# Odd units of value pages are issued from the scalar engine's queue in place of the GpSimd queue

## The chip, the cores and the metric

The kernel runs on one core of a Trainium2 chip. The core has five instruction streams that run side by side and meet only at semaphores: TensorE (PE, matrix products), VectorE (DVE), ScalarE (ACT), GpSimd (POOL) and SyncE (SP). Each has a sequencer that takes its instructions strictly in the order of the program; a DMA is started by such an instruction and then runs on the core's 16 DMA engines. The metric is the device time in microseconds (us) of one execution. The kernel before takes 1351.96 us in the median of three runs (1349.56 to 1352.51).

## The reference, cut to what matters

One inference step of a hybrid decoder layer, for a prompt group of 272 positions (16 meta tokens and 256) and a sample group of 8 sequences with 4 new positions each:

```python
q, k, v, iq, ik, iw, p = split_proj(x, w_in)          # one input projection feeds two mixers
a = attend(q, k, v, iq, ik, iw)                       # A: sparse attention, top-k keys by an indexer
m = einsum(pooled(p), w_pool) * pool_scale            # B: trailing means of 2, 4, 8, 16 positions
mix = einsum(concatenate([a, m]), w_out)
x = layer_norm(ALPHA * x + mix)
f = conv_ffn(x, w_up, conv_w, w_down)                 # gated MLP with a causal conv of width 3
x = layer_norm(ALPHA * x + f)
```

For the sample group the keys and values lie in a paged cache of 2048 positions a sequence. A page table (128 entries) says which physical page holds which 128 positions:

```python
k_sel = cache_k[phys, off]
v_sel = cache_v[phys, off]                            # p = softmax over the chosen keys
o = einsum('bqgrk,bqkgd->bqgrd', p, v_sel)
```

The kernel does not gather single rows: it multiplies whole pages of values with probabilities that are zero where a key was not chosen. All 128 value pages (256 KB each, 32 MB) are therefore read.

## The kernel before, in words

Everything is written out by hand for each engine, with semaphores; no scheduler changes an order. Weights come in chunks of 512 KB. For chunk n, SP loads `raw` (a ring of three), ACT rounds it to `w_hi` (`hi(n)`, line 1048), DVE takes the rest `w_lo` (`lo(n)`, line 1393), and PE multiplies (`chunk`, lines 466 to 468, three products for each tile). SP may load chunk n when `lo(n - 3)` is done.

The change lies in the stage from about 285 to 403 us of the profile. There PE works through the half of the output projection that belongs to the pooling mixer (chunks 58 to 73, `m_chunk`), and between these chunks it does the sample group's values and the prompt group's attention. Two tables set the order, and every engine's program walks them in the same way:

- `TURN`, five turns. In turn i PE transposes two blocks of the sample group's probabilities into PSUM (`probs_turn`, line 771), and ACT and DVE copy one block each into `p_tok` (`keep_probs`, lines 1196 and 1693). Then come chunk 58 + i, a transpose of v (`value_turn`) and two units of values (`sample_apply`, line 799).
- `FILL`, 24 fills, three for each of the prompt's eight heads. Between them PE does a head's scores (line 714), DVE the sums and maxima (line 1723), ACT the exponentials (line 1248), DVE the scaling (line 1730), and PE turns the result (line 727). After every second head PE applies the probabilities and ACT copies `a_hi` (line 1260). A fill holds a chunk, or a unit, or both.

A unit is four value pages: 32 units, four for each sequence. `load_value_unit` (line 321) reads four page numbers from the table in SBUF into registers (`page_numbers`, line 286: a TENSOR_LOAD and, for each number, register work with a bounds assertion), and starts four DMAs of 256 KB (line 333). Units 0 and 1 go into free slots of the key ring, the others into a ring of four slots, so that unit u may be loaded when unit u - 4 has been used (`v_used`, counted by PE after each unit). Unit 3 also waits for the output of the pooling state (`windowed`, `p_out`), and units 3 and 5 for the end of chunk 57 (`chunk_used` at 58).

Before the change SP issues the even units and POOL the odd ones (lines 995 and 996). POOL has no other work in this stage. ACT issues no DMA after its six constant tables at the start (line 1056); in the turns and fills it does `keep_probs`, `hi`, `keep_v`, `keep_sample` (line 1210, it empties a sequence's sum after its fourth unit) and the prompt's exponentials.

Of the kernel before, what the change touches and what calls it, by code (L numbers as in the profile page):

```python
# [97 lines left out]
def layer(nc, xT, w_iq, w_ik, w_in, w_out, w_up, w_down, kT_cache, v_cache, ik_cache, pages,  # L98
# [121 lines left out]
    with ExitStack() as ctx:  # L220
# [63 lines left out]
        def page_numbers(engine, first):  # L284

            return nc.values_load_multi_w_load_instructions(pt_sb[0:1, first:first + UNIT], engines=[engine],  # L286
                                                            min_val=0, max_val=NPHYS - 1)[1]
# [22 lines left out]
        def value_slot(u, i):  # L310

            if u < 2:
                return k_ring[:, KR // 2 + UNIT * u + i, :]
            slot = UNIT * ((u - 2) % 4) + i
            return v_ring_p[:, slot, :] if slot < VP else v_ring_x[:, slot - VP, :]

        def value_landed(u):

            return v_first[u] if u < 2 else v_in[(u - 2) % 4]

        def load_value_unit(eng, kind, u):

            if u < 2:
                eng.wait_ge(k_used, 31 + u)
            if u in (2, 3):
                eng.wait_ge(windowed, 8)
                eng.wait_ge(p_out, 16)
            if 3 <= u < 6:
                eng.wait_ge(chunk_used, MO)
            if u >= 6:  # L330
                eng.wait_ge(v_used, u - 3)
            for i, r in enumerate(page_numbers(kind, UNIT * u)):
                eng.dma_start(value_slot(u, i),
                              v_cache[bass.ds(r, 1)].rearrange("a p n -> p (a n)")).then_inc(value_landed(u), 16)
# [629 lines left out]
        @block.gpsimd  # L964
        def _(pool):
            PL = mybir.EngineType.Pool
            pool.memset(ones[:], 1.0).then_inc(preset, 1)
            pool.memset(tiny[:], EPS).then_inc(preset, 1)
            pool.memset(sc[:], NEG).then_inc(preset, 1)
            pool.memset(cand[:], 2.0).then_inc(preset, 1)  # L970
            pool.memset(tally[:].bitcast(f32), 0.0).then_inc(preset, 1)
            pool.memset(q_pad[:], 0.0).then_inc(preset, 1)
            pool.memset(p_score[:, 0:64], 0.0).then_inc(preset, 1)
            pool.wait_ge(pages_in, 16)
            pool.wait_ge(x_high, 1)
            for g, b in [(0, b) for b in range(DB)] + [(1, 0), (1, 1), (1, 2)]:
                for j in range(1 if (g, b) == (1, 2) else 2):
                    for i, r in enumerate(page_numbers(PL, NPG * b + 8 * j + 4 * g)):
                        pool.dma_start((ik_a, ik_b)[g][64 * j:64 * j + 64, b, i, :],
                                       ik_cache[bass.ds(r, 1)].rearrange("a p n -> p (a n)")).then_inc(ik_in[2 * g], 16)  # L980
            pool.wait_ge(p_acc, IH)
            pool.wait_ge(preset, 7)
            for i, (t0, n, keys, col) in enumerate(PQ):
                view = p_score[0:n, col:col + keys]
                pool.affine_select(out=view, in_=view, pattern=[[-1, keys]], compare_op=ALU.is_ge,
                                   fill=NEG if i else -FAR, base=t0, channel_multiplier=1).then_inc(p_causal, 1)

            pool.wait_ge(ctx_in, 16)
            pool.wait_ge(p_raw, IH)
            pool.wait_ge(iq_packed, 4)  # L990
            pool.memset(p_ext[:, :, 0:CTX], 0.0).then_inc(state_put, 1)
            pool.tensor_copy(p_ext[:, :, PS0:P_EXT].rearrange("p m (b w) -> p m b w", w=CTX + DQ)[:, :, :, 0:CTX],
                             p_state[:].rearrange("p m (b w) -> p m b w", w=CTX + DQ)[:, :, :, 0:CTX]).then_inc(state_put, 1)

            for u in range(1, 32, 2):
                load_value_unit(pool, PL, u)

            def centre(z, tmp, blocks, round_):

                pool.wait_ge(mean_kept, round_ + 1)  # L1000
                for k in blocks:
                    pool.tensor_tensor(z[:, k], z[:, k], tmp[:, 0], ALU.subtract).then_inc(centred, 1)  # L1002

            centre(z1[:, :, M0:T], ln_a, CENTRE[0], 0)
            pool.wait_ge(x1_lo, KB)
            pool.wait_ge(rows_out, 32)
            pool.wait_ge(v_out, 16)
            pool.wait_ge(p_out, 16)
            for i in range(NUP):

                for a in range(2):
                    if i:
                        pool.wait_ge(conv_v, i * 4)
                    pool.wait_ge(conv_in, 32)
                    src = c_state[:, 2 * i + FB * a:2 * i + FB * a + 2, 0:16].rearrange("p j (b w) -> p j b w", w=2)
                    dst = u_ext[:, 2 * a:2 * a + 2, PT:PT + 6 * DB].rearrange("p j (b w) -> p j b w", w=6)
                    pool.tensor_copy(dst[:, :, :, 0:2], src).then_inc(ctx_put, 1)  # L1017

                flat = c_state[:].rearrange("p j w -> p (j w)")
                for a in range(2):  # L1020
                    pool.wait_ge(g_free, i * 4 + (4 * SL_UP + 2 * a + 2))
                    pool.wait_ge(ctx_put, i * 2 + 2)
                    dst = flat[:, i * 36 + 18 * FB * a:i * 36 + 18 * FB * a + 36].rearrange("p (j b w) -> p j b w", b=9, w=2)
                    src = u_ext[:, 2 * a:2 * a + 2, PT - 2:PT + 52].rearrange("p j (b w) -> p j b w", w=6)
                    pool.tensor_copy(dst, src[:, :, :, 0:2]).then_inc(tail_put, 1)  # L1025

            pool.wait_ge(h_split, 2 * NUP)
            pool.wait_ge(tail_put, 2 * NUP)
            for k in range(KB):
                pool.tensor_tensor(z2[:, k], x_hi[:, k, META:T].bitcast(f32), x_lo[:, k, META:T].bitcast(f32),  # L1030
                                   ALU.add).then_inc(residual, 1)
            centre(z2, ln_b, CENTRE[1], 1)
# [3 lines left out]
        def _(act):  # L1036
# [155 lines left out]
            def keep_probs(k):  # L1192
                act.wait_ge(pt_t, k + 1)
                if k == 0:
                    act.wait_ge(chunk_used, MO)
                act.activation(p_tok[:, k // 4, :, k % 4 * 4:k % 4 * 4 + 4].rearrange("p b g (m q) -> p b (g m) q", q=DQ),
                               A[:, k % 2, :].rearrange("p (x b q) -> p b x q", b=4, q=DQ),
                               ACT.Copy).then_inc(pt_act, 1)

            def keep_new(g):  # L1200
                act.wait_ge(on_done, g + 1)
                act.activation(o_new[:, g, :], A[:, 1, :], ACT.Copy).then_inc(on_kept, 1)

            def keep_sample(b):
                act.wait_ge(v_used, 4 * (b + 1))
                if b == 0:
                    act.wait_ge(pt_t, 4)
                if b >= 2:
                    act.wait_ge(o_read, b - 1 + (b - 2) // 4)
                act.activation(o_sb[:, b % 2, :], A[:, 2, :], ACT.Copy).then_inc(o_kept, 1)  # L1210

            def keep_mix(g):
# [2 lines left out]
                act.activation(o_mix[:, g, :], A[:, 3, 128 * g:128 * g + 128], ACT.Copy,  # L1215
                               scale=stat[:, 16 + g:17 + g]).then_inc(mix_kept, 1)

            for i, (f, units) in enumerate(TURN):
                if i < 4:
                    keep_probs(2 * i)  # L1220
                if i == 4:
                    keep_new(0)
                hi(f + 2)
                if i < 3:
                    keep_v(i)
                if i == 3:
                    act.wait_ge(pn_t, 1)
                    act.activation(p_new[0:TS].rearrange("p g t -> p (g t)"), A[0:TS, 0, 0:256], ACT.Copy).then_inc(pn_kept, 1)
                if i == 4:
                    keep_new(1)  # L1230
                for w in units:
                    if w % 4 == 3:
                        keep_sample(w // 4)

            def fill(i):
                f, units = FILL[i]
                if f is not None:
                    hi(f + 2)
                if i and 15 in FILL[i - 1][1]:
                    keep_mix(0)  # L1240
                for w in units:
                    if w % 4 == 3:
                        keep_sample(w // 4)

            for n in range(NH):
                act.wait_ge(pa_m, n + 1)
# [765 lines left out]
```

## Time and profile before

| | |
|---|---|
| median of three runs | 1351.96 us |
| the profiled execution, its own time | 1351.73 us |
| its span, first to last instruction | 1350.1 us |
| mean granted TensorE clock | 0.992 |
| PE busy | 1307.5 us, 97% of the span |
| DVE, ACT, POOL busy | 767.4, 597.8, 172.9 us |
| moved by DMA | 271.50 MB, of it 249.84 MB from SP's queue, 19.54 MB from POOL's |

The span is 1.6 us shorter than the execution's time; what lies around it is not in the trace. Busy matmuls are pipelined and their ends are modelled, so a busy PE is not a PE at its peak, and a wait of PE is best read from the gaps between its instructions. Times in a timeline are counted from the span's start.

### The profile page before, as it was taken

To read this page: it belongs to the slowest core of one execution; us is meant where nothing else is said; L and a number is where in the kernel's file an instruction comes from. 1 tells how busy PE (TensorE), PEld (TensorE's weight loads), DVE (VectorE), ACT (ScalarE), POOL (GpSimd) and SP (SyncE) were. 2 spreads that over 40 slices of the span, in tenths; PEclk is the share of its full clock that TensorE was granted. 3 is DMA by queue.
4 is the path that set the end of the run, shared out by engine and by line. 5 is a ranking of instruction groups with operands and counts; after the bars stand their busy time and mean duration, and the time that the engine had idled before them with its cause. 6 is when DMAs were issued, how large, how long until landed. Compare 5 with 4: busy or idle time off the path is not lost.

```text
span 1350.1 us, 25403 instructions
## 1 busy us (share of the span) xinstructions
PE 1307.5 (97%) x9748; PEld 1214.4 (90%) x9748; DVE 767.4 (57%) x1261; ACT 597.8 (44%) x964; POOL 172.9 (13%) x293
## 2 busy tenths in 40 slices
PE   9889999999999999999999999999999999999995
PEld 8868777776659899999999999999999999999994
DVE  5556877784436576556656655655655545443434
ACT  5243322343333476455445546445545433333434
POOL 5520000022220041001100100100100500000002
PEclk9989999999999999999999999999999999999998
DMA  8668799978986545655555655555555655555552
GB/s 269 188 191 298 235 355 372 324 279 318 348 321 217 153 130 166 174 170 157 171 162 155 176 165 156 173 171 158 163 168 170 184 167 160 161 164 158 170 156 71
DMA packets 98124, 271.50 MB, mean 201 GB/s; under 512 B 13097, under 2 KB 20338, under 8 KB 97874
## 3 DMA queue, kind: packets, MB, share of 16 engines
q1 hardware_dynamic: 89650, 249.84, 59.4%
q0 software_dynamic: 7808, 19.54, 4.1%
q8 instruction: 76, 1.25, 0.4%
q10 hardware_dynamic: 544, 0.50, 0.1%
q14 instruction: 46, 0.38, 0.1%
HBM read 264.66 MB, written 5.18 MB: 200 GB/s over the span
## 4 chain that ended last, share of the span: by engine, by line
PE 83%; SPq 5%; DVE 4%; DMA 3%; issue 3%; ACT 1%; POOLq 0%; ACTq 0%; DVEq 0%; POOL 0%
PE G L466 26%; PE G L467 25%; PE G L468 25%; SPq L292 2%; PE A L799 2%; SPq L286 1%; DMA raw<-in_w_in 1%; PE A L614 1%; DMA raw<-in_w_iq 1%; DVE w_lo L1393 1%; SPq L307 1%; DMA raw<-in_w_out 1%; SPq L359 1%; DMA v_ring_x<-in_v_cache 1%; ACT w_hi L1048 1%
## 5 line engine op out<-in xcount | busy, mean ns | idle before, releaser
L1393 DVE TENSOR_TENSOR w_lo<-raw,w_hi 128x1024 fp32r<-128x1024 f32 x354 | 435.3, 1230 | 441.1 <-ACT w_hi L1048 440.2
L1048 ACT ACTIVATE w_hi<-raw 128x1024 fp32r<-128x1024 f32 x354 | 373.9, 1056 | 551.2 <-PE G L468 444.0
L466 PE MATMUL G<-x_hi,w_hi 128*128 128x290 f32 (+1 forms) x1856 | 558.9, 301 | 14.5 <-DVE w_lo L1393 6.9
L467 PE MATMUL G<-x_lo,w_hi 128*128 128x290 f32 (+1 forms) x1856 | 552.8, 298 | 0.0
L468 PE MATMUL G<-x_hi,w_lo 128*128 128x290 f32 (+1 forms) x1856 | 549.6, 296 | 0.0
L466 PEld LDWEIGHTS G<-x_hi,w_hi 128*128 128x128 f32 x1856 | 350.1, 189 | 23.9 <-issue 14.6
L467 PEld LDWEIGHTS G<-x_lo,w_hi 128*128 128x128 f32 x1856 | 351.9, 190 | 0.2
L468 PEld LDWEIGHTS G<-x_hi,w_lo 128*128 128x128 f32 x1856 | 349.6, 188 | 0.0
L466 PE MATMUL G<-h_hi,w_hi 128*128 128x288 f32 x704 | 208.9, 297 | 0.0
L467 PE MATMUL G<-h_lo,w_hi 128*128 128x288 f32 x704 | 207.7, 295 | 0.0
L468 PE MATMUL G<-h_hi,w_lo 128*128 128x288 f32 x704 | 207.1, 294 | 0.0
L466 PEld LDWEIGHTS G<-h_hi,w_hi 128*128 128x128 f32 x704 | 131.9, 187 | 1.4 <-issue 1.4
L468 PEld LDWEIGHTS G<-h_hi,w_lo 128*128 128x128 f32 x704 | 132.6, 188 | 0.0
L467 PEld LDWEIGHTS G<-h_lo,w_hi 128*128 128x128 f32 x704 | 132.1, 188 | 0.1
L1852 DVE SCALAR_TENSOR_TENSOR conv<-u_ext,cp_sb,conv 128x304 f32<-128x304 f32 x176 | 90.3, 533 | 44.0 <-ACT conv L1344 40.9
L1025 POOL COPY c_state<-u_ext 128x36 f32<-128x36 f32 x44 | 11.5, 261 | 369.1 <-ACT u_ext L1332 368.9
L1017 POOL COPY u_ext<-c_state 128x32 f32<-128x32 f32 x44 | 39.4, 926 | 136.0 <-DVE conv L1852 118.5
L1344 ACT ACTIVATE conv<-u_ext,cp_sb 128x304 f32<-128x304 f32 x88 | 51.4, 636 | 0.0
L1002 POOL TENSOR_TENSOR z<-z,ln_b 128x288 f32<-128x288 f32 x10 | 8.7, 905 | 263.0 <-ACT ln_b L1298 263.0
L1331 ACT ACTIVATE u_ext<-G 128x258 f32<-128x258 f32 x88 | 33.6, 382 | 17.0 <-PE G L468 14.3
L466 PE MATMUL G<-a_hi,w_hi 128*128 128x290 f32 x128 | 38.6, 301 | 2.3 <-DVE z L1844 1.4
L466 PE MATMUL G<-m_hi,w_hi 128*128 128x290 f32 x128 | 40.3, 315 | 0.0
(298 smaller groups left out, 1134.5 us busy)
## 6 DMA issues: line engine op xcount, KB each, us to landing
raw<-in_w_up SPq DMA_DIRECT2D x176, 512.0 KB, 3.6
raw<-in_w_down SPq DMA_DIRECT2D x88, 512.0 KB, 3.6
k_ring<-in_kT_cache SPq DMA_DIRECT2D x128, 256.0 KB, 4.2
raw<-in_w_in SPq DMA_DIRECT2D x48, 512.0 KB, 5.6
raw<-in_w_out SPq DMA_DIRECT2D x32, 512.0 KB, 6.5
v_ring_x<-in_v_cache POOLq DMA_DIRECT2D x44, 256.0 KB, 6.3
v_ring_p<-in_v_cache SPq DMA_DIRECT2D x32, 256.0 KB, 4.8
v_ring_x<-in_v_cache SPq DMA_DIRECT2D x28, 256.0 KB, 4.1
```

What stands on the lines that cost most here:

```text
L286: return nc.values_load_multi_w_load_instructions(pt_sb[0:1, first:first + UNIT], engines=[engine], min_val=0, max_val=NPHYS - 1)[1]
L292: eng.dma_start(ik_b[64 * j:64 * j + 64, b, i, :], ik_cache[bass.ds(r, 1)].rearrange("a p n -> p (a n)")).then_inc(ik_in[1], 16)
L466: pe.matmul(out, hi, xh, start=start, stop=False)
L467: pe.matmul(out, hi, xl, start=False, stop=False)
L468: return pe.matmul(out, lo, xh, start=False, stop=stop)
L799: mm = pe.matmul(A[32 * i:32 * i + 32, 2, :], p_tok[:, b // 4, b % 4, UNIT * u + i, :], value_slot(w, i), start=u == 0, stop=u == 3)
L1017: pool.tensor_copy(dst[:, :, :, 0:2], src).then_inc(ctx_put, 1)
L1048: act.activation(w_hi[:, c, 0:width], raw[:, c, 0:width], ACT.Copy).then_inc(hi_done, 1)
L1331: act.activation(u_ext[:, j, 0:PT], G[:, j, 0:PT], ACT.Copy).then_inc(act_own, 1)
L1344: act.activation(conv[:, j, 0:UO], u_ext[:, j, 0:UO], ACT.Identity, scale=cp_sb[:, t, 0:1], bias=cp_sb[:, t, 3:4]).then_inc(conv_a, 1)
L1393: dve.tensor_tensor(w_lo[:, c, 0:width], raw[:, c, 0:width], w_hi[:, c, 0:width].bitcast(f32), ALU.subtract).then_inc(lo_done, 1)
L1852: return dve.scalar_tensor_tensor(out=conv[:, j, 0:UO], in0=u_ext[:, j, w:w + UO], scalar=cp_sb[:, t, w:w + 1], in1=conv[:, j, 0:UO], op0= ...
```

## The change

The loop over the odd units leaves GpSimd's program. The same 16 units are issued by ACT: units 1, 3 and 5 ahead of the first turn, and unit u + 4 at the end of the turn or fill that holds the odd unit u. The waits are those of `load_value_unit`, which is unchanged.

```diff
@@ gpsimd
-            for u in range(1, 32, 2):
-                load_value_unit(pool, PL, u)
@@ scalar, ahead of the loop over TURN
+            def load_odd_units(units):
+                for u in units:
+                    if u % 2 and 7 <= u + 4 < 32:
+                        load_value_unit(act, mybir.EngineType.Activation, u + 4)
+
+            for u in (1, 3, 5):
+                load_value_unit(act, mybir.EngineType.Activation, u)
@@ scalar, at the end of each turn and of each fill, behind keep_sample
+                load_odd_units(units)
```

In the three places below a row is one instruction of ACT, in ACT's order; "ISA" rows are register work. Lines of the changed kernel are numbered two lower than before on ACT up to the loop over `TURN`, and seven higher after it.

ACT at the start of the turns, before: the four copies of v, the last two copies of the pooling mixer's result, and then the first turn.

```order
L1170 ACTIVATE v_t<-G 128x304 [waits tile_done] x3
L1170 ACTIVATE v_t<-G 128x304 [waits chunk_used]
L1142 ACTIVATE m_hi<-A,psc 128x290 [waits pool_mm] x2
L1196 ACTIVATE p_tok<-A 128x4x128 [waits chunk_used,pt_t]
L1048 ACTIVATE w_hi<-raw 128x1024 [waits chunk_used,raw_in0]
L1190 ACTIVATE v_tok<-A 104x512 [waits v_turned]
```

The same place now, in two pieces; ten rows of unit 3, of the same kind as unit 5's, stand between them.

```order
L1168 ACTIVATE v_t<-G 128x304 [waits chunk_used]
L1140 ACTIVATE m_hi<-A,psc 128x290 [waits pool_mm] x2
L286 TENSOR_LOAD pt_sb [waits k_used]
L286 ISA x8
L333 ISA
L333 DMA k_ring<-in_v_cache 128x512
L333 ISA
L333 DMA k_ring<-in_v_cache 128x512
L333 ISA
L333 DMA k_ring<-in_v_cache 128x512
L333 ISA
L333 DMA k_ring<-in_v_cache 128x512
```

```order
L286 TENSOR_LOAD pt_sb [waits chunk_used]
L286 ISA x8
L333 ISA
L333 DMA v_ring_x<-in_v_cache 128x512
L333 ISA
L333 DMA v_ring_x<-in_v_cache 128x512
L333 ISA
L333 DMA v_ring_x<-in_v_cache 128x512
L333 ISA
L333 DMA v_ring_x<-in_v_cache 128x512
L1194 ACTIVATE p_tok<-A 128x4x128 [waits chunk_used,pt_t]
L1046 ACTIVATE w_hi<-raw 128x1024 [waits chunk_used,raw_in0]
```

Three units, twelve DMAs in all, now stand between the last `m_hi` and the first copy into `p_tok`.

ACT in the first head of the fills, before: the head's turned probabilities (`prob_t`), and then the exponentials of the next head.

```order
L1256 ACTIVATE prob_t<-A 128x466 [waits pa_t]
L1248 ACTIVATE prob,tiny<-prob,tiny 50x64 [waits pa_m]
L1248 ACTIVATE prob,tiny<-prob,tiny 104x168
L1248 ACTIVATE prob,tiny<-prob,tiny 104x272
L1048 ACTIVATE w_hi<-raw 128x1024 [waits chunk_used,raw_in0]
```

The same place now.

```order
L1263 ACTIVATE prob_t<-A 128x466 [waits pa_t]
L286 TENSOR_LOAD pt_sb [waits v_used]
L286 ISA x8
L333 ISA
L333 DMA v_ring_x<-in_v_cache 128x512
L333 ISA
L333 DMA v_ring_x<-in_v_cache 128x512
L333 ISA
L333 DMA v_ring_x<-in_v_cache 128x512
L333 ISA
L333 DMA v_ring_x<-in_v_cache 128x512
L1255 ACTIVATE prob,tiny<-prob,tiny 50x64 [waits pa_m]
```

A unit stands between the two, and its first instruction waits until PE has used the unit of the same fill. Ten fills and three turns now hold such a unit. On POOL the rows of line 333 and their register work are gone, and nothing else moved; PE, DVE and SP keep their order.

## Rows read from the trace of the kernel before

**Rows 1.** The fills' stretch: length, PE, PEld, DVE, ACT, POOL busy, clock, DMA share, GB/s.

```profile
322.00:403.00 81.00, 79.53 (x585) 50.11 (x584) 32.98 (x109) 30.15 (x79) 21.45 (x40) 1.00 0.92 332
```

**Rows 2.** Waits of PE, 285 to 406 us: total, times, longest.

```profile
PE A L727 <- DVE prob L1730: 1.1, 1, 1.1
PE A L815 <- ACT o_sb L1210: 0.7, 1, 0.7
PE A L799 <- DMA v_ring_x<-in_v_cache: 0.2, 1, 0.2
```

**Rows 3.** Timeline of ACT into the first turn: start, duration, line, operation.

```profile
285.70 0.50 ACT L1142 ACTIVATE m_hi<-A,psc 128x290 fp32r<-128x290 f32 x1 [0.31 <-PE A L630]
286.14 0.60 ACT L1196 ACTIVATE p_tok<-A 128x512 f32<-128x512 f32 x1
```

**Rows 4.** Timeline of PE in the first turn, units 0 and 1.

```profile
290.11 1.92 PE L799 MATMUL A<-k_ring,p_tok 128*32 128x512 f32 x16
```

**Rows 5.** Issuing a unit on SP and POOL: line 286 (281:284.5), timeline of line 333.

```profile
L286 SPq TENSOR_LOAD <-pt_sb x1: 296/296/296, 282.9 to 282.9; - x1
L286 POOLq TENSOR_LOAD <-pt_sb x1: 328/328/328, 283.0 to 283.0; - x1
...
284.40 1.88 SPq L333 DMA_DIRECT2D v_ring_x<-in_v_cache  x4
284.89 1.12 POOL L333 DMA_DIRECT2D v_ring_p<-in_v_cache  x2 [8.95 <-issue]
286.06 1.12 POOL L333 DMA_DIRECT2D v_ring_x<-in_v_cache  x2
```

**Rows 6.** Timeline of ACT and its queue, the constant tables of line 1056.

```profile
19.25 0.45 ACTq L1056 DMA_DIRECT2D new_sb<-in_new_c  x1
19.72 0.45 ACTq L1056 DMA_DIRECT2D rope_i<-in_rope_c  x1
20.69 0.71 ACT L1039 ACTIVATE x_hi<-x_raw 128x608 fp32r<-128x608 f32 x1 [2.83 <-issue]
```

**Rows 7.** An earlier stop of PE: its timeline, then stretches as in rows 1.

```profile
77.71 0.58 PE L466 MATMUL G<-x_hi,w_hi 128*128 128x290 f32 x1 [4.67 <-ACT q_t L1091]
...
76.00:78.00 2.00, 0.29 (x1) 0.32 (x2) 0.70 (x1) 1.79 (x4) 0.60 (x2) 0.55 1.07 377
80.00:82.00 2.00, 2.00 (x10) 2.00 (x10) 1.93 (x5) 0.00 (x0) 0.67 (x2) 0.50 0.87 312
82.00:84.00 2.00, 2.00 (x13) 2.00 (x13) 0.55 (x2) 0.37 (x1) 1.40 (x3) 0.74 1.16 319
84.00:86.00 2.00, 2.00 (x17) 2.00 (x16) 1.27 (x3) 0.69 (x1) 0.00 (x0) 1.00 0.81 278
```

**Rows 8.** Timelines of ACT, DVE and PE around one fill of each kind.

```profile
380.90 1.90 PE L799 MATMUL A<-v_ring_x,p_tok 128*32 128x512 f32 x16
385.33 0.35 ACT L1248 ACTIVATE prob<-prob,tiny 50x64 f32<-50x64 f32 x1 [3.90 <-DVE tiny L1726]
386.94 0.73 DVE L1730 TENSOR_SCALAR prob<-prob,tiny 50x64 f32<-50x64 f32 x3
388.09 0.73 PE L727 MATMUL A<-ident,prob 50*64 50x50 f32 x5
...
362.97 0.60 ACT L1210 ACTIVATE o_sb<-A 128x512 f32<-128x512 f32 x1 [3.82 <-PE A L799]
365.43 0.35 ACT L1248 ACTIVATE prob<-prob,tiny 50x64 f32<-50x64 f32 x1 [1.86 <-DVE tiny L1726]
367.04 0.73 DVE L1730 TENSOR_SCALAR prob<-prob,tiny 50x64 f32<-50x64 f32 x3
368.41 0.73 PE L727 MATMUL A<-ident,prob 50*64 50x50 f32 x5
```

**Rows 9.** DMA issues of the page: count, KB each, median us to landing.

```profile
v_ring_x<-in_v_cache POOLq DMA_DIRECT2D x44, 256.0 KB, 6.3
v_ring_x<-in_v_cache SPq DMA_DIRECT2D x28, 256.0 KB, 4.1
```

More of the change, by code:

```diff
@@ L1243, in fill @@
                         keep_sample(w // 4)
+                load_odd_units(units)
             for n in range(NH):
```

## Prediction

> **What bounds the kernel now.** I read the page's busy times first: PE is busy for 97% of the span, so time is won or lost only where PE stands still. Then I read the stretch in which the moved work lies. In the fills PE is busy for 79.5 of 81 us at full clock, and the DMA engines are busy too, at a share of 0.92 and 332 GB/s [rows 1]. Third, the waits of PE from the first turn to the last unit: the reader is to see that there are three, 1.1, 0.7 and 0.2 us, and that only the last is for a page that POOL loaded [rows 2]. So all that better loading of the odd units can give back directly is 0.2 us, and all that can be gained here is 2.0 us, 0.15% of the kernel. Last I read the timelines of ACT and PE, because ACT, unlike POOL, has work in this stage that PE waits for.
>
> **The price of a unit on an issuing queue.** On SP a unit begins with the TENSOR_LOAD at 282.9; its four DMA instructions begin at 284.40 and end 1.88 us later [rows 5]. That is 1.5 us for the page numbers and their bounds, 1.9 us for the DMAs, 3.4 us in all. On POOL the TENSOR_LOAD is at 283.0 and the last DMA ends at 286.06 + 1.12 = 287.2, so 4.2 us. No row shows ACT with such a unit. What ACT shows is its constant tables at the start: they are issued 0.47 us apart (19.25, 19.72), and the next ACTIVATE stands 2.83 us behind "issue" [rows 6]. So ACT does not compute while its queue issues, and it issues a DMA as fast as SP does (1.88 / 4 = 0.47 us). I take SP's 3.4 us, the nearest row. The bounds are 1.9 us (the DMA instructions alone, if the page numbers cost ACT nothing) and 4.7 us (POOL's 4.2 and 0.5 more, if the TENSOR_LOAD has to wait for an ACTIVATE of 0.50 us that still runs [rows 3]).
>
> The TENSOR_LOAD itself takes 0.30 us on SP and 0.33 us on POOL [rows 5]. The Trainium skill (DMA: Bandwidth & Descriptors, section "Latency and other measured facts") gives about 600 ns as the floor for this instruction, twice what these rows show. By that figure a unit would take 3.7 us and the estimate of the sum below would rise by ten times 0.3 us (three units at the start, seven stops in the fills), an estimate of 1365.7; where the two differ the rows decide, and the sum goes by them.
>
> **Removed.** POOL loses 16 units. Nothing in the stage waited for POOL but the one 0.2 us, and POOL's next work is far behind it. Saved: at most 0.2 us.
>
> **Added ahead of the first turn: units 1, 3 and 5.** ACT's sequencer is free when the last copy of m_hi is dispatched at 285.70; before, the first copy into p_tok followed at 286.14 and took 0.60 us [rows 3]. All three units' waits have been met by then, since POOL issued unit 3, which waits for the most, at 284.89 [rows 5]. Three units take 10.2 us, so p_tok starts at 295.9 and ends at 296.5. PE's unit 0 needs it; before, PE began that unit at 290.11 [rows 4]. PE runs in order and has nothing else to take, so it stands for 296.6 - 290.1 = 6.5 us. This is the largest term. Behind p_tok on ACT stands hi(60), and behind that DVE's lo(60): ten microseconds later for both, but chunk 60 comes two turns on, and DVE's own delay (about 8 us) stays under what PE has lost by then (6.5 and the clock's share), so no second stop follows. Unit 1 itself is issued by 289.1; even with a landing of 6.3 us [rows 9] it is there at 295.4, before the p_tok.
>
> With 1.9 us for a unit this stop is 2.0 us; with 4.7 us it is 10.4 us.
>
> **The clock after the stop.** The trace has one stop of this kind: PE stood for 4.67 us until 77.71, and the granted clock fell while it stood. The reader is to see 0.55 between 76 and 78, 0.50 (the 1.2 GHz level) until 82, and 0.74 from 82 to 84, so full speed again at about 83.0 [rows 7]. In 2 us at the low level 10 matmuls ran, at the full one 17. From 77.71 to 83.0 that lost 5.3 x (1 - 10/17) = 2.2 us. I take the same 2.2 us after a stop of 6.5 us; the bounds are 0, if the clock holds, and 2.7 us, if all of 5.3 us runs at half speed.
>
> **Added in the turns: units 7, 9 and 11.** Each holds the next ACT copy for 3.4 us, less the 0.6 us of the o_sb copy under which it starts [rows 8]: about 2.8 us late. What needs that copy on PE stands behind a chunk, 24 products, which take 24 x 2 / 17 = 2.8 us at the full rate [rows 7]. So it just fits: I put 0, and 1 us at the upper end.
>
> **Added in the fills: ten units.** Three come ahead of a_hi, where the next scores have the slack: 0. Four look like the first pattern [rows 8]: PE ends the odd unit at 380.90 + 1.90 = 382.8, ACT issues until 386.2, and the exponentials that began at 385.33 come 0.9 us late. DVE's scaled probabilities, done at 386.94 + 0.73 = 387.67, move by as much, and PE, which took them at 388.09, had 0.4 us in hand. PE stops for 0.45 us, four times: 1.8 us. Three look like the second: ACT dispatches o_sb at 362.97, the sequencer issues under it until 366.4, the exponentials come 0.9 us late (365.43), and PE has 368.41 - 367.77 = 0.64 us in hand: 0.3 us or a little less, three times 0.7 together. Sum 2.5 us. With 1.9 us for a unit it is 0; with POOL's 4.2 us the seven stops grow by 0.8 us each, to 8.1 us.
>
> **Sum**, on the profiled execution's own 1351.7 us, which lies 0.3 us under the median: 6.5 + 2.2 + 0 + 2.5 - 0.2 = 11.0, so 1362.7 us, 0.8% slower. The lower bounds together give 1351.7 + 2.0 - 0.2 = 1353.5; the upper ones 10.4 + 2.7 + 1 + 8.1 = 22.2, so 1373.9.
>
> **Rivals.**
> - *The hardware queue pays.* SP's pages land after a median of 4.1 us, POOL's after 6.3 [rows 9], in a stretch whose DMA engines are nearly full. If the odd pages land two microseconds sooner, the chunks beside them may too, and the 2.0 us of PE's waits go: 1349.7 us, no slower. It decides only if ACT's holds cost nothing, that is if three units pass before p_tok is late: (290.1 - 285.7 - 0.65) / 3 = 1.2 us for a unit. Four DMA instructions alone take 1.9 us [rows 5]. 4%. The Trainium skill (DMA: Bandwidth & Descriptors, section "Issuing engine by pattern") says that the hardware queues of Sync and Scalar are generally faster than GpSimd's; the landing times agree with it. By that rule this case would come out faster.
> - *The first stop alone.* ACT needs less than 2.9 us for a unit, so the fills cover it (the first pattern's 0.9 us late falls to 0.4), the stop is 5.0 us or less, and the clock may hold. With 2.9 us and no fall of the clock: 1351.7 + 5.0 - 0.2 = 1356.5. For it: ACT's bare issues. Against it: SP and POOL both need 1.3 to 1.5 us for the page numbers. 13%.
> - *ACT pays POOL's price*, 4.2 us for a unit, or its register load waits for the running ACTIVATE: stop 8.9, clock 2.2, fills 8.1: 1370.7. For it: 4.2 us is a row of another engine that also computes. 15%.
> - My forecast, 1362.7, its own range 1359 to 1367: 68%.
>
> That the issues do not move as the diff says is excluded by ACT's order in the section on the change.
>
> **Numbers.** The range 1356 to 1372 holds the forecast and most of the two slower neighbours. A measurement of this kernel tells about 0.2%, 2.7 us, from no change. Only the first rival, and the lower bound of all costs at once, come to within that: faster 2%, same 4%, slower 94%.
>
> **What would show it.** In the profile after: the first p_tok of ACT (its line two lower) starts near 296 instead of 286.1, and PE's unit 0 near 296.6 with a gap of some 6.5 us ahead of it, put down to ACT; the clock row has a fall of some 7 us there; twelve DMA rows of ACT's queue lie between 287 and 296, each 0.3 to 0.45 us; PE's waits for DVE's scaling (line 1730) show seven times, 0.2 to 0.5 us each, instead of once; outside 285 to 420 us no stage changes its length. I am wrong in the size if the distance of TENSOR_LOADs on ACT is far from 3.4 us, and in the mechanism if unit 0 starts on time, or if PE waits for pages (DMA) rather than for ACT and DVE.

## The result, and the profile after

The changed kernel takes 1368.81 us in the median of its runs (1365.69 to 1371.53), beside 1351.68 us for the kernel before on the same chip: a ratio of 1.0116, 95% interval 1.008 to 1.0153. It is slower by about 17 us. The forecast, 1362.7 us, had the direction and the places; the time is 6 us above the point and inside the range.

Lines of ACT are two lower than before up to the first turn and seven higher behind it. First PE's waits from 285 to 433 us (total, times, longest), which answer to [rows 2]:

```profile
PE A L799 <- ACT p_tok L1194: 8.0, 1, 8.0
PE A L727 <- DVE prob L1737: 4.8, 6, 2.1
...
PE A L815 <- ACT o_sb L1208: 0.7, 1, 0.7
PE A L789 <- ACT o_new L1200: 0.2, 1, 0.2
```

Two new lines hold 12.8 us. PE waits for ACT's copy into p_tok and for DVE's scaled probabilities, and for no page. The old 1.1 and 0.2 us are gone. The timelines of ACT with its queue, and of PE, at the first of the two (for [rows 3, 4]):

```profile
288.06 0.50 ACT L1140 ACTIVATE m_hi<-A,psc 128x290 fp32r<-128x290 f32 x1 [0.31 <-PE A L630]
289.68 2.81 ACTq L333 DMA_DIRECT2D k_ring<-in_v_cache  x4
294.73 0.84 ACTq L333 DMA_DIRECT2D v_ring_p<-in_v_cache  x2
295.73 4.08 ACTq L333 DMA_DIRECT2D v_ring_x<-in_v_cache  x6
299.91 0.60 ACT L1194 ACTIVATE p_tok<-A 128x512 f32<-128x512 f32 x1 [11.35 <-issue]
...
300.56 1.94 PE L799 MATMUL A<-k_ring,p_tok 128*32 128x512 f32 x8 [8.03 <-ACT p_tok L1194]
```

From m_hi to p_tok ACT needs 299.91 - 288.06 = 11.85 us, where it took 0.44 before. The whole stage lies 2.4 us later in this execution than in the profiled one of before, owing to earlier stretches that the change does not touch (an extra fall of the clock at 70 us among them). The stretches around the stop and around the first stop in the fills (columns as in [rows 1]; the clock is the third number from the end):

```profile
296.00:298.00 2.00, 0.00 (x0) 0.00 (x0) 0.00 (x0) 0.00 (x0) 0.00 (x0) 0.50 1.02 405
302.00:304.00 2.00, 2.00 (x12) 0.20 (x4) 1.93 (x5) 0.00 (x0) 0.00 (x0) 0.50 1.03 397
304.00:306.00 2.00, 2.00 (x14) 1.87 (x11) 1.86 (x7) 0.72 (x2) 0.00 (x0) 0.57 0.16 62
306.00:308.00 2.00, 2.00 (x17) 2.00 (x17) 1.93 (x5) 0.83 (x1) 0.00 (x0) 1.00 0.00 0
346.00:349.00 3.00, 2.51 (x15) 1.19 (x15) 1.66 (x3) 0.96 (x2) 0.00 (x0) 0.61 1.00 384
349.00:352.00 3.00, 3.00 (x17) 1.48 (x10) 0.00 (x0) 0.60 (x1) 0.00 (x0) 0.82 0.69 239
```

The clock falls to 0.50 (1.2 GHz) during the stop and stays there for five microseconds after PE resumes, and it falls again behind the first stop in the fills. That stop, in the timelines of ACT, DVE and PE:

```profile
340.50 3.55 ACTq L333 DMA_DIRECT2D v_ring_x<-in_v_cache  x4
344.10 0.35 ACT L1255 ACTIVATE prob<-prob,tiny 50x64 f32<-50x64 f32 x1 [5.43 <-issue]
...
345.70 0.73 DVE L1737 TENSOR_SCALAR prob<-prob,tiny 50x64 f32<-50x64 f32 x3
...
346.49 1.09 PE L727 MATMUL A<-ident,prob 50*64 50x50 f32 x5 [2.06 <-DVE prob L1737]
```

The chain is the one that the prediction drew from [rows 8]: ACT issues, the exponentials behind it start late, DVE's scaling moves with them, PE stands. But the four DMA instructions took 3.55 us here, not the 1.9 of SP [rows 5].

To compare runs, the stage is cut at three marks of each profile: the start of the last m_hi copy, of unit 0, of the first head's turn (line 727), and of chunk 74 (us, worked out from the starts of those rows):

| kernel | m_hi to unit 0 | to the first turn | to chunk 74 | sum |
|---|---|---|---|---|
| before | 4.4 | 34.9 | 87.3 | 126.6 |
| changed | 12.5 | 36.5 | 93.6 | 142.6 |

The loss of 16.0 us is 8.1 ahead of unit 0, 1.6 up to the first turn (before has its 1.1 us wait there), and 6.3 in the fills.

### The profile page after: what moved, and what is told of

It reads as the page before. It is cut to its first block, busy times and chain, and to the rows that moved or that the text cites. A ratio compares the mean times of both kernels' runs of the same rounds, so it can differ in the third digit from the quotient of the medians.

```text
span 1366.8 us, 25405 instructions
## 1 busy us (share of the span) xinstructions
PE 1312.8 (96%) x9748; PEld 1216.5 (89%) x9748; DVE 767.6 (56%) x1261; ACT 597.5 (44%) x964; POOL 139.5 (10%) x229
## 4 chain that ended last, share of the span: by engine, by line
PE 80%; DVE 5%; SPq 4%; DMA 4%; issue 3%; ACTq 2%; ACT 2%; DVEq 0%
PE G L466 24%; PE G L467 24%; PE G L468 24%; DMA raw<-in_w_in 2%; PE A L799 2%; ACTq L333 2%; DMA raw<-in_w_iq 1%; SPq L292 1%; DVE w_lo L1400 1%; SPq L286 1%; SPq L307 1%; PE A L614 1%; ACT w_hi L1046 1%; ACTq L286 1%; ACT prob L1255 1%
## 5 line engine op out<-in xcount | busy, mean ns | idle before, releaser
L466 PE MATMUL G<-x_hi,w_hi 128*128 128x290 f32 (+1 forms) x1856 | 558.9, 301 | 12.8 <-DVE w_lo L1400 6.4
L466 PEld LDWEIGHTS G<-x_hi,w_hi 128*128 128x128 f32 x1856 | 349.9, 189 | 22.3 <-issue 12.6
L1000 POOL TENSOR_TENSOR z<-z,ln_a 128x290 f32<-128x290 f32 x15 | 15.0, 1037 | 335.9 <-ACT ln_a L1305 335.9
```

Of the source, the lines that this page charges most:

```text
L466: pe.matmul(out, hi, xh, start=start, stop=False)
```

## The experiments

Theory A: ACT's sequencer is held while it issues, so what stands behind a unit in ACT's order comes late, and the clock falls behind the long stops. Theory B: the pages' way through ACT's hardware queue is what costs. C and D came up on the way.

**Where the loss lies.** Units 3 and 5 have landing semaphores of their own in both runs.

```diff
@@ first_three_on_pool: gpsimd / scalar
+            for u in (1, 3, 5):
+                load_value_unit(pool, PL, u)
-            for u in (1, 3, 5):
-                load_value_unit(act, mybir.EngineType.Activation, u)
@@ only_first_three_on_act: gpsimd / scalar, turns and fills
+            for u in range(7, 32, 2):
+                load_value_unit(pool, PL, u)
-                load_odd_units(units)
```

> Units 1, 3 and 5 are issued by POOL as before, units 7 to 31 by ACT as in the changed kernel (units 3 and 5 get landing semaphores of their own). Theory A, ACT's sequencer is held by each unit, and what stands behind the unit on ACT comes late: the 8.0 us stop ahead of unit 0 and the fall of the clock behind it vanish, PE's waits for DVE's scaled probabilities in the fills stay at 4 to 5 us in all; 1351.7 + 3.7 to 5.1 = 1355.4 to 1356.8 us. Theory B, pages loaded by ACT's hardware queue come later or crowd the other transfers, whichever units they are: 13 of 16 units keep 13/16 of the 17 us, about 1365.5 us.

> Only units 1, 3 and 5 are issued by ACT, ahead of the first copy into p_tok as in the changed kernel; units 7 to 31 stay on POOL. Theory A: the 8 us stop and the clock's fall behind it stay, the fills' waits for the scaled probabilities go back to about 1 us; 1351.7 + 8.0 + 2.1 = 1361.8 us, and this loss and that of the run with the first three on POOL add up to the 17 us of the whole change. Theory B: 3 of 16 units, 3/16 of 17 us: 1355 us.

Measured: 1359.85 us (ratio 1.005, 1.0031 to 1.0068) and 1360.22 us (1.0073, 1.0048 to 1.0097). By marks: 4.4 + 34.4 + 97.3 and 12.3 + 35.1 + 87.3. Over before's stage that is 9.4 and 8.0 us, together 17.4 for the 16.0 of the whole change. Three units ahead of p_tok cost nearly as much as thirteen in the turns and fills: the place decides, not the number. The second is near what A expected (1361.8); the first is 3 us above A's upper end, though well under B's 1365.5. Its waits of PE, the longest a stop of 1.7 us that ends at 332.8, and its stretches behind that stop:

```profile
PE A L728 <- DVE prob L1738: 4.7, 7, 1.7
```

```profile
334.00:336.00 2.00, 2.00 (x10) 0.34 (x2) 0.00 (x0) 0.66 (x2) 0.00 (x0) 0.50 0.98 361
...
342.00:344.00 2.00, 2.00 (x15) 0.39 (x8) 0.32 (x2) 0.00 (x0) 0.00 (x0) 0.50 0.03 10
344.00:346.00 2.00, 2.00 (x18) 1.30 (x10) 0.20 (x2) 0.00 (x0) 0.00 (x0) 1.00 0.13 8
```

The waits are as in the changed kernel, but the clock stays low for 10 us here, three times as long as behind the like stop there. How far the clock falls differs from run to run: the four of the eight runs at 1355.7 to 1358.3 us have a mean granted clock of 0.992 or 0.993, the four at 1361.4 to 1364.1 us, the profiled one among them, 0.987 to 0.990. So the 3 us go with the clock; why it stays low for so long in some runs is not shown.

**The hold without the pages.** This kernel makes 64 small transfers that nobody reads.

```diff
+                if hold:
+                    eng.dma_start(ik_d[:, 4 * (UNIT * (u // 2) + i):...],
+                                  v_cache[bass.ds(r, 1)].rearrange("a p n -> p (a n)")[:, 0:4])...
+                    continue
@@ POOL issues units 1, 3, ... 31 as before; ACT calls with hold=True
```

> POOL issues all odd units as before. ACT issues at the changed kernel's places the same page-number reads, waits and as many DMAs, but each moves 16 bytes for each of 128 partitions into an unused tile instead of a 256 KB page (64 small transfers that nobody reads). Theory A, the loss is the time for which ACT's sequencer is held: the stop ahead of unit 0 (7 to 8 us) and the fills' waits for the scaled probabilities come back without any page moved; 1364 to 1370 us. Theory B, the loss is in the pages' way through the hardware queue: 1351 to 1354 us.

Measured: 1366.56 us (1.0124, 1.0097 to 1.015). PE's waits, 285 to 433 us (lines are seven to ten higher here):

```profile
PE A L806 <- ACT p_tok L1203: 8.3, 1, 8.3
PE A L734 <- DVE prob L1747: 3.3, 7, 1.2
```

Both stops are there while every page goes POOL's old way. By marks it is 12.8 + 35.8 + 90.6: of the loss of 16.0 us the hold alone brings 12.6, the whole of the part ahead of unit 0 (8.4 us) but only half of the part in the fills (3.2 of 6.3). In the fills the first stop is 1.2 us and not 2.1, and no fall of the clock follows it. So B is not needed for four fifths of the loss; whether moving the pages themselves makes up the rest of the fills is not shown by this run.

**Units 1, 3 and 5 behind the copy.**

```diff
@@ scalar, turns
-            for u in (1, 3, 5):
-                load_value_unit(act, mybir.EngineType.Activation, u)
                 if i < 4:
                     keep_probs(2 * i)
+                if i == 0:
+                    load_value_unit(act, mybir.EngineType.Activation, 1)
...
+                if i == 0:
+                    load_value_unit(act, mybir.EngineType.Activation, 3)
+                    load_value_unit(act, mybir.EngineType.Activation, 5)
                 load_odd_units(units)
```

> All odd units stay on ACT, but unit 1 is issued behind the first copy into p_tok and units 3 and 5 at the end of the first turn; nothing else moves. Theory A: p_tok is copied 0.5 us behind the last m_hi again, PE takes unit 0 on time, the 8 us stop goes and in its place comes at most a wait of about 2 us for the page of unit 1 (issued by 290, landed 4 us later, due at 292); the fills' stops stay; 1351.7 + 2 + 3.7 to 5.1 = 1357.4 to 1358.8 us. Theory B: the same pages in the same queue, so about 1368 us.

Measured: 1367.19 us (1.0111, 1.0094 to 1.0129), no better than the changed kernel. Theory A failed here. By marks it is 4.4 + 43.7 + 97.7. The first two together are 48.1 us, in the changed kernel 49.0; the fills are 4.1 us longer than there, with 6.0 us of waits for the scaled probabilities and a fall of the clock of 10 us (the profiled execution took 1373.1 us, the longest of the five). The timelines of ACT and PE:

```profile
288.29 0.60 ACT L1194 ACTIVATE p_tok<-A 128x512 f32<-128x512 f32 x1
289.91 3.10 ACTq L333 DMA_DIRECT2D k_ring<-in_v_cache  x4
...
292.26 1.06 PE L799 MATMUL A<-k_ring,p_tok 128*32 128x512 f32 x8
300.60 1.94 PE L799 MATMUL A<-k_ring,p_tok 128*32 128x512 f32 x8 [7.28 <-DMA k_ring<-in_v_cache]
```

p_tok and unit 0 are on time, and PE then stands 7.3 us for the page of unit 1, until the same moment (300.6). Two causes lay one beneath the other, and taking one away shows the second. The reason stands in a row of the kernel before that the prediction had not read, POOL's timeline:

```profile
273.65 2.29 POOL L333 DMA_DIRECT2D k_ring<-in_v_cache  x4 [117.36 <-issue]
```

POOL, with nothing else to do, issued unit 1 at 273.65; only its wait for the key ring stood ahead of it. ACT reaches that place in its order at 289.7, behind the transfers that SP has just started. Call this theory D: the transfer starts 16 us later, into full DMA engines.

**Page numbers read ahead**, with the first three units as in the changed kernel, and then together with the run above (there the first three units' numbers are read some chunks earlier).

```diff
                 f, units = FILL[i]
+                numbers = read_ahead(units)
                 if f is not None:
                     hi(f + 2)
...
-                load_odd_units(units)
+                load_odd_units(numbers)
```

> As the changed kernel, but units 7 to 31 have their page numbers read into ACT's registers at the start of the turn or fill; at its end only the four DMA instructions remain. The first three units are as in the changed kernel. Theory A: at the place where the exponentials wait, ACT is held 1.4 to 1.9 us for a unit in place of 3.3 to 4.9; by the lower bound of the prediction (1.9 us) the fills' stops go, so PE's waits for the scaled probabilities fall from 4.8 us to under 1.5, the second fall of the clock goes too, and the time is 1363.5 to 1365.5 us. Rival, the order on ACT does not matter there but the number of its instructions does, or the pages' way: 1368 to 1369 us.

> All odd units stay on ACT, with both cures: unit 1 behind the first copy into p_tok, units 3 and 5 at the end of the first turn, and all page numbers read ahead (those of the first three some chunks earlier). Theory A: neither stop is left, at most a wait of 1 us for the page of unit 1; 1352 to 1354 us, the time of the kernel before, with no page moved back to POOL. Theory B, the hardware queue itself costs: over 1360 us.

Measured: 1361.0 us (1.0062, 1.0039 to 1.0085) and 1363.33 us (1.007, 1.0043 to 1.0096). By marks 12.3 + 35.9 + 87.5, and 4.4 + 43.6 + 87.6. PE's waits of the first:

```profile
PE A L799 <- ACT p_tok L1194: 7.9, 1, 7.9
...
PE A L799 <- DMA v_ring_p<-in_v_cache: 0.4, 1, 0.4
```

The first run is below the 1363.5 to 1365.5 us expected. No wait for the scaled probabilities is left in it, and the fills are as long as before although ACT still issues ten units in them. The same number of instructions costs nothing where ACT has the time. The second run missed: unit 1 was issued from 287.46 to 289.5, and PE could take it only at 299.57, after a stop of 7.2 us.

**Theory D by itself, on POOL's queue, and the cure on ACT's.**

```diff
@@ late_on_pool: the kernel before, gpsimd
+            pool.wait_ge(m_high, 8)
             for u in range(1, 32, 2):
                 load_value_unit(pool, PL, u)
@@ one_early_rest_behind: behind_and_ahead, scalar
                 if i == 30:
+                    load_value_unit(act, mybir.EngineType.Activation, 1, first[1])
                     keep_exp(1)
@@ unit_1_early: the changed kernel, scalar; unit 1 at the same place, numbers read there
-            for u in (1, 3, 5):
+            for u in (3, 5):
```

> The kernel before, but POOL waits for the last copy of m_hi (286.2) before it issues unit 1, and so units 1, 3 and 5 come about 12 us later than before on POOL's own queue; ACT issues nothing. Theory D, the start of the transfer decides, not the queue: p_tok and unit 0 are on time, and PE stops at unit 1 for its page, 6 to 9 us, with a fall of the clock behind it; 1358 to 1362 us. Theory B, it takes ACT's hardware queue to make the page late: a stop of at most 3 us, 1352 to 1355 us.

> All odd units on ACT, page numbers read ahead, units 3 and 5 at the end of the first turn, as in the run with both cures; but unit 1 is issued in ACT's idle time of 4.2 us ahead of the sample group's second exponential, at about 276, near the time at which POOL issued it (273.7). Theory D, the pages of unit 1 came late in that run because ACT reached their issue 14 us later than POOL had, and then stood behind SP's unit 4 and chunk 61 on the DMA engines: no stop of PE ahead of units 0 and 1, no fall of the clock; 1352 to 1354 us, as the kernel before. Theory B, a page issued by ACT's queue lands late wherever it is issued: a stop of several us at unit 1 stays, 1358 to 1363 us.

> As the changed kernel, but unit 1 alone is moved to ACT's idle time ahead of the second exponential; units 3 and 5 stay ahead of the first copy into p_tok, page numbers are read at the place. Theory A, the hold is a price for each unit: two units of 3.4 to 4 us in place of three, so the stop ahead of unit 0 is 8.0 - 4.4 = 3.6 us, up to 4.4; the fall of the clock may stay; the fills' stops stay at 4 to 5 us; 1363 to 1365 us. Rival, any unit ahead of p_tok costs the whole stop: 1368 us.

Measured: 1361.88 us (1.0072, 1.0046 to 1.0098), 1355.52 us (1.0025, 1.0006 to 1.0043) and 1364.31 us (1.0083, 1.0058 to 1.0108). The first kernel's timelines of POOL and PE:

```profile
291.14 2.29 POOL L333 DMA_DIRECT2D k_ring<-in_v_cache  x4 [135.77 <-issue]
...
301.42 1.94 PE L799 MATMUL A<-k_ring,p_tok 128*32 128x512 f32 x8 [7.26 <-DMA k_ring<-in_v_cache]
```

The same stop stands on POOL's own queue: the late start decides, not the queue. And with unit 1 issued in ACT's idle time at 274.6, the marks of the second kernel are 4.4 + 33.8 + 89.1 = 127.3, 0.7 us over before's stage; no stop is left ahead of units 0 and 1, and all odd units are still on ACT. What is left in its profile are waits of 1.3 us for a page and 0.8 us for the scaled probabilities. Its profiled execution took 1352.5 us; the median of its runs is 3 us above that, 4.0 us above before and 1.5 us over the upper end expected. Where those lie, no profile shows; the three runs above 1358 us have the lowest mean granted clocks (0.988 and 0.989), which points at the clock for a part of it, but this stays open. In the third, two units ahead of p_tok stop PE for 4.5 us where three did for 8.0, so the hold is a price per unit.

**The clock.** Eight products are added, and their result is overwritten.

```diff
+                if i == 0:
+                    for _ in range(8):
+                        pe.matmul(A[:, 2, :], ident[:], s_all[:, 0, 0:512], start=True, stop=True)
                 for w in units:
                     sample_apply(w)
```

> As the changed kernel, but PE does eight products of 128x512 (f32, identity times the probabilities, into the bank that unit 0 overwrites) in the first turn ahead of unit 0, about 7 of the 8 us for which it stands there. Theory A with the clock term: the granted clock stays at full speed behind the stop, which saves about 2 us there; 1366 to 1367 us, and the clock row shows no fall between 295 and 306 us. Rival, the clock falls whatever PE does or its fall costs nothing: no change, 1368 to 1369 us.

Measured: 1365.47 us (1.0082, 1.0059 to 1.0105). Its stretches in and behind the stop:

```profile
296.00:298.00 2.00, 2.00 (x6) 0.90 (x5) 0.00 (x0) 0.00 (x0) 0.00 (x0) 1.00 1.03 414
302.00:304.00 2.00, 2.00 (x21) 1.12 (x17) 1.94 (x4) 0.71 (x2) 0.00 (x0) 1.00 1.06 407
```

The clock stays at 1.00. From unit 0 to the first turn it takes 34.2 us, in the changed kernel 36.5: the fall costs 2.3 us. The median lies 0.5 us under the range expected; the clock does not fall in this run's fills either, so its time gains by more than the one fall.

**What lengthens the issue.** Theory C: ACT's long rows come from SP working at the same time.

```diff
@@ sync, ahead of the turns
+            sp.wait_ge(pt_act, 1)
             load_value_unit(sp, SPE, 4)
             load_chunk(61)
```

> As the changed kernel, but SP waits for the first copy into p_tok before it issues unit 4, chunk 61 and the rows of v, so that SP issues nothing while ACT issues units 1, 3 and 5. Theory C, the long rows of ACT's unit (DMA instructions of 0.6 to 0.8 us, a register load of 1.06 us in place of 0.34 and 0.31) come from both queues issuing at once: three units take 9.6 to 10 us in place of 11.85, the stop ahead of unit 0 is 5.8 to 6.2 us in place of 8.0; the time 1366 to 1368 us if the later transfers of SP are still in time, more if unit 4 then comes late. Rival, the long rows belong to these units themselves (the key ring, the first load): 11.85 and 8.0 us stay.

Measured: 1366.76 us (1.0099, 1.0074 to 1.0123). ACT's timeline:

```profile
286.04 0.50 ACT L1141 ACTIVATE m_hi<-A,psc 128x290 fp32r<-128x290 f32 x1 [0.30 <-PE A L631]
287.66 1.86 ACTq L333 DMA_DIRECT2D k_ring<-in_v_cache  x4
296.19 0.60 ACT L1195 ACTIVATE p_tok<-A 128x512 f32<-128x512 f32 x1 [9.65 <-issue]
```

Three units now take 10.15 us and the stop is 6.3 us, both a little over what C expected and far from its rival's 11.85 and 8.0. The pages of unit 1 land faster too, so it is not the late start by itself that makes a page late, but a start among SP's transfers; the issues of ACT's queue (count, KB, median us to landing), of this kernel and then of the changed one:

```profile
k_ring<-in_v_cache ACTq DMA_DIRECT2D x4, 256.0 KB, 3.0
```

```profile
v_ring_x<-in_v_cache ACTq DMA_DIRECT2D x44, 256.0 KB, 6.0
...
k_ring<-in_v_cache ACTq DMA_DIRECT2D x4, 256.0 KB, 8.1
```

The total hardly moves, since SP's late transfers stop PE elsewhere: ACT stands 5.3 us for a late chunk, DVE comes late behind it, and from unit 0 to the first turn it takes 38.1 us, in the changed kernel 36.5, with one new wait:

```profile
PE A L772 <- DVE p_tok L1701: 1.6, 1, 1.6
```

The Trainium skill (Perfetto Trace Analysis, section "DMA Instruction — HWDGE (DVE, Sync)") says that the row of such a DMA instruction includes a wait for a lock on a descriptor generator that two sequencers share; its diagram names VectorE and SyncE, and a note there says that for ScalarE and SyncE the mechanism is the same. This run agrees, but it does not single the lock out: in the fill shown above two of ACT's DMA rows took 1.05 us each while SP issued nothing. Full DMA engines alone do not make a row long either: in the changed kernel the last eight of the first twelve rows took 0.34 us each, from 294.73 to 299.8, with the DMA share at 1.02 and more. Whether it is the lock or the backlog of transfers from SP stays open.

## Why the prediction was right, and where it was short

- *Direction and mechanism: right.* The stop ahead of unit 0 is put down to ACT, the clock falls behind it, and the fills' waits are for DVE's scaling, six instead of seven. The hold alone gives 12.6 of the 16.0 us.
- *Price of a unit, 3.4 us: too low in place, right when undisturbed.* Three units took 11.85 us, not 10.2, which adds 1.5 us to the 6.5 of the stop. With SP silent they took 10.15. The twelve DMA rows were forecast at 0.3 to 0.45 us; the longest took 0.83.
- *Clock after the stop, 2.2 us: right*, 2.3 measured. The fall was 10 us long and not some 7, but half of it lay within the stop. What the sum left out is that a stop of 2 us in the fills can bring it down too: 6.3 us in the fills less 4.8 of waits leaves 1.5.
- *Turns, 0: right* (0.2 us).
- *Fills, 2.5 us: mis-sized.* The waits are 4.8 us. The time that PE has in hand was read rightly; the length of a unit was not, above all that of the first, which took 4.9 us and not 3.4 (from the register load at 339.13 to the end of the last DMA row, 340.50 + 3.55 = 344.05). Measured in that way, the units ahead of the four stops of the first pattern took 4.92, 3.37, 3.74 and 3.60 us in the changed kernel, and PE's stops behind them are 2.06, 0.52, 0.88 and 0.74 us: each is 2.85 or 2.86 us shorter than its unit, where the prediction had 3.4 - 0.45 = 2.95. So any longer issue counts in full, and the first unit alone makes 1.6 of the 2.3 us by which the waits are over.
- *Removed, 0.2 us:* gone, and the 1.1 us of [rows 2] with it.
- *Unit 1 "is there at 295.4, before the p_tok": wrong.* The 6.3 us to landing is a median over the whole run [rows 9]; at this place it was 7 to 9 us by the pages' median on either queue, and 3.0 with SP silent. That it cost the forecast nothing is luck: the hold lasted as long (p_tok is done at 299.91 + 0.60 = 300.51, and in the run with the copy on time PE still stood until 300.60). It would have made any forecast for a cure wrong.
- *The rival that the hardware queue pays: refuted.* Odd pages land after 6.0 us on ACT's queue and 6.3 on POOL's, and a late unit 1 stops PE for 7.3 us on both. The changed kernel is slower, and no wait for a page stands in its list.

The sum by the marks is 8.1 + 1.6 + 6.3 = 16.0 us, against 11.0 predicted; of the 5.0 us between them the fills make 3.8 (2.3 of waits, 1.5 of clock) and the stop 1.6; the stretch between them gives back 0.4, with the 1.1 us wait of before that is gone.

## What to carry to other kernels

Issuing a DMA is work for the sequencer that does it, 3.2 to 4.9 us here for four pages with numbers from a table; on an engine that computes, count it against the next instruction in its order, and put it where that engine waits anyway. Moving an issue also moves the start of the transfer: compare the time at which the old engine reached it with the time at which the new one will. When a stop is removed and the time stays, look whether a second cause ends at the same moment.

## What the runs showed of the hardware

- No ACTIVATE that stands behind an issue in ACT's order started before the issue was done: four pages with their numbers took 3.2 to 4.9 us of ACT's sequencer in the changed kernel, and four small transfers in their place 3.2 to 4.2 us.
- A DMA instruction of 0.34 us on ACT's queue took up to 1.05 us in the changed kernel; with SP silent, all twelve of the first three units took 0.34 to 0.35 us.
- PE standing for 8.0 us lost the full clock until 5 us after it resumed; with eight products in that stop the clock did not fall. Behind shorter stops it varied: 3.4 us at the low level behind 2.06 us in the changed kernel, 10 us behind 1.7 us with the first three units on POOL.
